# Layout of the gate products, order of the key ranking and start of the gating in a mixture-of-experts stage

### What does this kernel compute?

```
q = (h @ w_query).reshape(t, 8, 2, 128)
scores = einsum('thcd,hcnd->thcn', q, sub_keys)          # 128 keys per half
top_s, top_i = top_k(scores, 16)
cand_s = top_s[..., 0, :, None] + top_s[..., 1, None, :]   # 16 x 16
cand_i = top_i[..., 0, :, None] * 128 + top_i[..., 1, None, :]
best_s, pos = top_k(cand_s, 16)
gate = softmax(best_s)
act = gelu(einsum('td,thkd->thk', h, expert_u[idx]))
y = einsum('thk,thkd->td', gate * act, expert_v[idx])
```

### Which lines change?

The gate products (`first_gated`, `second_gated`) and the copy of the second half go through their data with tokens innermost (runs of four tokens) where they had the expert half j innermost; the copy scales by 1/GATE_UP, so that `second_gated` is a plain product. `hotg` is stored as two pairs of tokens, made by two instructions where it was one of four adjacent tokens. The two candidate rankings come after all eight groups of key scores. The constants set when the steps come, in u tiles.

```diff
-KEYS_AFTER = {1: 2, 3: 3, 5: 4, 7: 5, 18: 6, 20: 7}
-EXP_AT, IDS_AT, GATES_AT = 33, 35, 37
+KEYS_AFTER = {1: 2, 2: 3, 3: 4, 4: 5, 6: 6, 7: 7}
+EXP_AT, IDS_AT, GATES_AT = 28, 31, 33
@@
-        hotg = sb("hotg", [2, 2, P, 4], F16)
+        hotg = sb("hotg", [2, 2, 2, P, 2], F16)
@@ gate_tokens
-                        last = mm(ps[:, i * P:(i + 1) * P], hot1[:, e % 2, :, i], hotg[:, e % 2, part, :, i],
+                        last = mm(ps[:, i * P:(i + 1) * P], hot1[:, e % 2, :, i], hotg[:, e % 2, part, i // 2, :, i % 2],
@@ second_gates
-                nc.scalar.copy(gput[:, e % 2, :].rearrange("p (t j) -> p t j", t=4),
-                               banks[2 + e % 2][:, :].rearrange("p (t j) -> p t j", t=4)[:, :, HD:P]
-                               ).then_inc(s_gcp, 1)
+                nc.scalar.mul(gput[:, e % 2, :].rearrange("p (j t) -> p j t", t=4),
+                              banks[2 + e % 2][:, :].rearrange("p (t j) -> p j t", t=4)[:, HD:P, :],
+                              1.0 / GATE_UP).then_inc(s_gcp, 1)
@@ ranking
                     wait_read(dve, name)
+            for tb in range(TB):
                 link(nc.vector.tensor_copy(idx1f[:, tb, :, :].rearrange("p a b -> p (a b)"), idx1[:, tb, :]))
@@ one_hots
-                tt(hotg[:, b, :, :, :], hot2[:, b, :, :].unsqueeze(1).to_broadcast([P, 2, P, 4]),
-                   gates[:, :, t:t + 4].unsqueeze(2).to_broadcast([P, 2, P, 4]), ALU.mult).then_inc(s_oh, 1)
+                for part in range(2):
+                    ins = tt(hotg[:, b, part], hot2[:, b, :, :].rearrange("p n (a i) -> p a n i", a=2),
+                             gates[:, part, t:t + 4].rearrange("p (a i) -> p a i", a=2).unsqueeze(2).to_broadcast(
+                                 [P, 2, P, 2]), ALU.mult)
+                ins.then_inc(s_oh, 1)
@@ first_gated
-                w = half_weights(0)[:, 4 * e:4 * e + 4, :]
-                g = banks[2 + e % 2][:, :].rearrange("p (t j) -> p t j", t=4)[:, :, 0:HD]
+                w = area[1].rearrange("p (j t) -> p j t", t=T)[:, :, 4 * e:4 * e + 4]
+                g = banks[2 + e % 2][:, :].rearrange("p (t j) -> p j t", t=4)[:, 0:HD, :]
                 stt(w, g, 1.0 / GATE_UP, w, ALU.mult, ALU.mult).then_inc(s_gdr, 1)
@@ second_gated
-                w = half_weights(1)[:, 8 * k:8 * k + 8, :]
-                g = gget[:, k % FETCH, :].rearrange("p (t j) -> p t j", t=8)
-                stt(w, g, 1.0 / GATE_UP, w, ALU.mult, ALU.mult).then_inc(s_gd2, 1)
+                w = area[0].rearrange("p (j t) -> p j t", t=T)[:, :, 8 * k:8 * k + 8].rearrange(
+                    "p j (g t) -> p j g t", g=2)
+                g = gget[:, k % FETCH, :].rearrange("p (g j t) -> p j g t", g=2, t=4)
+                tt(w, w, g, ALU.mult).then_inc(s_gd2, 1)
```

More of the change, by code:

```diff
@@ L626, in quarter @@
             return ring[:, n % RING, r * 512:(r + 1) * 512]
-        def half_weights(half):
-            return area[1 - half].rearrange("p (j t) -> p t j", t=T)
         NORMS = ["h1", "mem", "post1", "h2", "post2", "h3", "h4"]
```

### What does the profiler show before the change?

One profiled execution on the slowest core, in us unless ns is written; L12 is line 12 of the kernel. 1 busy time (PEld: TensorE's weight loads), 2 busy tenths in 40 slices (PEclk: granted clock), 3 DMA queues, 4 the chain that ended last, 5 costly groups with the idle time before them and its releaser, 6 DMA issues.

```text
span 1586.2 us, 22733 instructions
## 1 busy us (share of the span) xinstructions
PE 1469.2 (93%) x8952; PEld 1270.3 (80%) x8952; DVE 899.1 (57%) x1507; ACT 742.8 (47%) x1356; POOL 945.8 (60%) x665
## 2 busy tenths in 40 slices
PE   5898998999997699979998989999999999999998
PEld 2685667699885698658998989999998777788886
DVE  4645884346312687452597492977764787832222
ACT  2442112555544566344544545444444554555554
POOL 0640001367765354145799899766675998986775
PEclk9895555999999899989999999999999999999999
DMA  9342342444554232023544545455555666555552
GB/s 385 122 159 106 107 177 87 148 163 169 186 186 159 80 133 107 27 97 143 199 174 160 186 160 186 163 173 170 173 173 199 215 226 228 212 194 186 190 199 90
DMA packets 48298, 261.65 MB, mean 165 GB/s; under 512 B 5440, under 2 KB 14016, under 8 KB 19008
## 3 DMA queue, kind: packets, MB, share of 16 engines
q1 hardware_dynamic: 37984, 249.58, 44.1%
q10 hardware_dynamic: 10208, 10.63, 1.9%
HBM read 250.75 MB, written 9.44 MB: 164 GB/s over the span
## 4 chain that ended last, share of the span: by engine, by line
PE 72%; DVE 12%; PEld 6%; ACT 3%; POOL 3%; issue 2%; PEldq 1%; DMA 1%; DVEq 0%; SPq 0%; ACTq 0%
PE bank L703 31%; PE bank L1301 22%; PE bank L735 16%; PEld bank L735 6%; POOL v_lo L1786 2%; PE bank L1080 1%; DVE arena L1901 1%; DMA ring<-w_dram 1%; ACT arena L1357 1%; DVE ada L1901 1%; DVE arena L2338 1%; DVE x L1878 1%; PE bank L832 1%; POOL v_lo L1778 0%; DVE arena L2475 0%
## 5 line engine op out<-in xcount | busy, mean ns | idle before, releaser
L1786 POOL TENSOR_TENSOR v_lo<-ring,v_hi 128x512 fp32r<-128x512 f32 x448 | 652.1, 1470 | 162.1 <-ACT v_hi L1716 151.7
L1778 POOL TENSOR_TENSOR v_lo<-ring,d_hi 128x512 fp32r<-128x512 f32 x213 | 293.5, 1387 | 467.5 <-ACT d_hi L1399 399.0
L1716 ACT CAST v_hi<-ring 128x512 fp32r<-128x512 f32 x512 | 317.5, 621 | 395.2 <-PE bank L703 223.5
L703 PE MATMUL bank<-hT_hi,v_hi 128*128 128x256 f32 x1024 | 292.8, 286 | 8.7 <-POOL v_lo L1786 8.7
L703 PE MATMUL bank<-hT_lo,v_hi 128*128 128x256 f32 x1024 | 287.8, 281 | 0.0
L703 PE MATMUL bank<-hT_hi,v_lo 128*128 128x256 f32 x1024 | 286.2, 279 | 0.0
L1399 ACT CAST d_hi<-ring 128x512 fp32r<-128x512 f32 x236 | 144.0, 620 | 183.7 <-PE bank L735 145.1
L1301 PE MATMUL bank<-v_hi,mix_hi 128*128 128x512 f32 x512 | 207.3, 405 | 6.4 <-DVE mix_lo L2480 6.4
L1301 PE MATMUL bank<-v_hi,mix_lo 128*128 128x512 f32 x512 | 202.1, 395 | 0.0
L703 PEld LDWEIGHTS bank<-hT_hi,v_hi 128*128 128x128 f32 x1024 | 193.9, 189 | 10.2 <-POOL v_lo L1786 8.2
L1301 PE MATMUL bank<-v_lo,mix_hi 128*128 128x512 f32 x512 | 200.4, 391 | 0.0
(11 more groups left out here) (316 smaller groups left out, 2460.4 us busy)
## 6 DMA issues: line engine op xcount, KB each, us to landing
ring<-w_dram SPq DMA_DIRECT2D x228, 1024.0 KB, 4.8
gate_dram<-gput ACTq DMA_DIRECT2D x64, 128.0 KB, 2.5
gget<-gate_dram SPq DMA_DIRECT2D x32, 256.0 KB, 4.2
x<-x_dram SPq DMA_DIRECT2D x1, 1024.0 KB, 5.6
arena<-mem_dram ACTq DMA_DIRECT2D x1, 1024.0 KB, 12.6
out_dram<-x SPq DMA_DIRECT2D x1, 1024.0 KB, 4.0
arena<-const_dram ACTq DMA_DIRECT2D x1, 884.0 KB, 8.8
arena<-vec_dram ACTq DMA_DIRECT2D x1, 144.0 KB, 4.6
```

The lines of the kernel that those rows point to most:

```text
L703: return nc.tensor.matmul(out_, lhsT, rhs, start=start, stop=stop)
L1716: nc.scalar.copy(v_hi[:, r, :], quarter(at, r)).then_inc(s_vhi, 1)
L1778: nc.gpsimd.tensor_tensor(v_lo[:, r, :], dense_quarter(d, r), d_hi[:, r, :], ALU.subtract).then_inc(s_dpl, 1)
L1786: nc.gpsimd.tensor_tensor(v_lo[:, r, :], quarter(at, r), v_hi[:, r, :], ALU.subtract).then_inc(s_plo, 1)
```

### How long did it take before?

| | before |
|---|---|
| median of three runs | 1588.87 us |
| the profiled execution | 1588.08 us, span 1586.2 us |
| TensorE busy | 1469.2 us (93%) |
| VectorE busy | 899.1 us (57%) |
| GpSimd busy | 945.8 us (60%) |
| ScalarE busy | 742.8 us (47%) |
| mean granted TensorE clock | 0.931 |
| chain that ended last: TensorE | 72% of the span |
| one conversion `v_hi` on ScalarE (L1716) | 622 ns, mean from 1000 us on |
| eight weight loads of one gate group (L703) | 0.82 us |
| gate matmuls (L703, `bank<-hotg,hot`) from 1000 us on | 69.0 us busy, 496 of them |
| one key group ranked (L2385 to L2389), 849.25 us on | 6.9 us for four rankings |

### What happened to the run time?

Change in run time: -1.0%.

The kernel after took 1573.11 us, the median of four runs (1567.56 to 1576.24); before, on the same chip, 1588.92 us. The ratio is 0.9899 with a 95% interval from 0.9881 to 0.9918, 15.8 us less by the medians. The profiled executions took 1576.24 and 1588.08 us, with spans of 1574.4 and 1586.2 us.

What follows compares the result with a forecast made beforehand. TensorE was taken to bound both stages, except where a longer VectorE chain paced the first 30 v tiles. Gains of 12 + 1 + 5 = 18 us gave 1571 us, range 1552 to 1581.

Steps and rivals of the forecast that it cites:

- a chain of a conversion, a low part, a product and the low weights: First 30 v tiles: ScalarE 0.62, then VectorE 0.85, 2.43 and 1.79 us; 5.7 us a tile, falling to 5.1.
- The 5.39: V tiles after the gate products: TensorE's time in us for a tile of 24 matmuls, from 89 in 20 us.
- The size of the v tiles' gain: V tiles: 10.6 us from some 28 tiles giving away 0.38 each, another 2 from one tile; together about 12.
- the tile with two products: V tile near 1304 us: TensorE idled 2.2 us at granted clock 0.91; should give back another 2 us.
- the neighbour: V tiles: instruction of the same shape, used to size the changed gate product at 1.8 us at most.
- The gate matmuls: U tiles: eight take 0.82 us; half the stride could give 10 to 25 us, 4 chances in 10, counted 5.
- VectorE hidden in the u tiles: U tiles' gating: VectorE needs about 3.1 us a group against about 3.8 us available, so it stays hidden.
- The two instructions for the gated one-hots: U tiles, VectorE: replace a single 0.73 us instruction, perhaps 1.2 us together.
- 12, 1 and 5 us: Gains summed to 18 us: v tiles 12, start of the gating 1, faster gate matmuls 5.
- The rival that ended at 1595 us: U tiles: one-hot instructions 1.1 us each beside GpSimd, 64 groups lose 19 us against 13 won; slower given 0.07.
- The earlier start: U tiles: ranking earlier only moves hidden work and gives 1 us at the start of the gating.

### Why was the prediction right, and where one of its steps missed?

The main cause of the measured gain is the gate product in the v tiles. With the products and the copy changed alone the kernel took 1575.2 us, 12.0 of the 15.8 us, and its v tiles took 353.5 us where they had taken 365.3; the remaining changes together brought the other 3.8 by the medians, which is not clear of noise. The prediction said 1571 us (1552 to 1581) and the measurement is 1573.1.

- **What bounded the v tiles.** The prediction named a chain of a conversion, a low part, a product and the low weights, 5.7 us against the 5.39 us that TensorE needs. That held: with the product at 0.69 us in place of 2.43, the tiles come every 5.50 us and VectorE idles 3.60 us in each. The 5.39 came from counting 89 matmuls in 20 us; such a count takes in the matmuls that only partly lie in the stretch. By their starts they come every 0.229 us, 5.50 us for 24, and so do VectorE's starts in each tile.
- **The size of the v tiles' gain.** It was put at 12 us, 10.6 for some 28 tiles that each give away 0.38 us and 2 for the tile with two products, and measured 11.8 us (365.3 to 353.4). That the total fits is luck: TensorE's and VectorE's starts before show some 18 tiles at 5.77 us, which is 4.9 us over 5.50. The tile with two products gave 4.0 us, 2.4 of waiting and 1.6 of eight matmuls that started 0.43 us apart behind it, at a granted clock of 0.66. Another wait near 1240 us gave 1.2 us, and the first v tile, where fewer matmuls run at that slow pace, 1.2 us.
- **The price of the product.** It was bounded by the neighbour at 1.8 us and is 0.69: none of the 32 products was longer than 0.69 us, and the low weights beside them fell from 1.68 us on average to 0.75, so they mostly miss GpSimd's instructions. GpSimd's own low parts in that stretch fell from 1.86 to 1.39 us. With a plain product in the old order the kernel took 1586.3 us and the product 1.28 us alone, so the order of the elements did it, not the operation. The Trainium skill, "SBUF — State Buffer", section "SBUF: two separate sides", has consecutive accesses to one 16-byte line at full rate, with two of them in a line enough, and a penalty for each access that crosses to a new line; the trace agrees, with 1.28 us for single fp32 elements 1 KB apart and 0.69 us for four in a row.
- **The gate matmuls.** The prediction gave 4 chances in 10 that pairs make them faster, and counted 5 us. They are: eight take 0.47 us where they took 0.87, 25.6 us in 64 groups. In two kernels where VectorE was relieved (one leaves out most of GpSimd's low parts during the gating, the other the low part of the gates) this came out nearly in full, with u tiles of 421.0 and 422.5 us against 446.9.
- **VectorE hidden in the u tiles.** This is the step that failed: "at about 3.1 us a group it stays hidden". Its four lines have 3.96 us of durations a group where they had 2.86, and a pace of 3.75 us by the starts. VectorE is busy 195 of 200 us, and TensorE, at 198.5 of 200 us before, drops to 185.3. The two instructions for the gated one-hots were put at 1.2 us together and took 1.53. The two comparisons that make the one-hots were put at no change and went from 1.34 to 2.10 us; the first product fell from 0.76 to 0.41. The extra time is in waiting. Four instructions a group read two SBUF operands, and in the rows those that meet a low part on GpSimd last until its end. With GpSimd's low parts cut to 16 columns (the rest of them left out), the same four take 0.43 us where they took 0.76 to 1.10, and the kernel 1550.9 us. With one of the four left out, the one for the low part of the gates, the kernel took 1552.6 us. The Trainium skill, "SBUF — State Buffer", the same section, describes an exclusive lock on a port pair for a whole instruction, taken by whichever starts first of a GpSimd operation and a VectorE operation with two SBUF inputs, the latter only against a GpSimd operation that reads SBUF, as the low parts do; the traces agree, with 0.33 us in GpSimd's pauses and up to 1.44 beside it, and `first_gated`, whose other operand is in PSUM, never slowed (0.42 us at most).
- **The sum.** The prediction added 12, 1 and 5 us. The v tiles gave 11.8, and the u tiles, put at 6, gave 1.6 in the traces. There two misses nearly cancel, which is luck: 25.6 us won on TensorE, about 24 lost to VectorE. The rival that ended at 1595 us had VectorE at 4.1 us a group against 3.8 for TensorE. Measured, TensorE alone would start a group every 3.71 us with four tokens side by side and every 3.30 us with pairs, and with VectorE as the bound a group starts every 3.63 us (by the starts of the first product; 3.75 us with the first one-hots counted in). So VectorE costs nothing that was there before, but takes nearly all of what the pairs win, and that gain the rival left out.
- **The earlier start.** The prediction gave it 1 us. With the ranking order and the starts of before and all else changed the kernel took 1578.2 us, 5.1 more, and its u tiles 3.8 us more. With four adjacent tokens in place of pairs the new schedule brought nothing (1578.9 us against 1575.2 for the products and the copy alone; where those 3.7 us went was not traced, the u tiles show 1.3 of them). So it pays only where VectorE is the bound, and little, since a gating spread over 31 tiles in place of 27 meets 124 of GpSimd's instructions in place of 108.

### What carries over to other kernels?

A saving on the engine that bounds a stage is worth no more than the slack of the next one: count for that engine the waits at a shared port, not only the instructions' own time. An instruction with two SBUF operands on VectorE beside a busy GpSimd should be priced at its long form unless the profile shows that it falls into the pauses. On VectorE, put the dimension that is contiguous in memory innermost, even if a run is only four elements long.

### What did the runs show of the hardware?

- A matmul whose moving operand is 128 columns of fp16 runs faster with 4 bytes from column to column than with 8: eight of them in 0.47 us against 0.87, with the stationary operand's layout, at 8 bytes, unchanged. By the rule on 16-byte lines that the Trainium skill states in "SBUF — State Buffer", section "SBUF: two separate sides", both steps would run at full rate, with two and four columns in a line; for the moving operand the measurement decides against that. Whether 2 bytes would be faster still was not tried.
- A PSUM operand read at a step of 512 bytes costs VectorE and ScalarE little. `first_gated` with it takes 0.33 us for 256 elements from its start to the next, while an instruction of 512 elements with every operand in sequence takes 0.61. The scaled copy on ScalarE takes 0.380 us with it and 0.377 in the old order.
- A full VectorE beside GpSimd has no fixed pace: 3.48 us for the same group with 1.69 of GpSimd's instructions in it, 3.75 with 1.94. By an estimate from the durations of these kernels and of the one with short low parts, each of GpSimd's instructions made it wait about 0.97 us.
- A wait of TensorE's can cost more than itself: behind a gap of 2.59 us between two starts in the v tiles before, at a granted clock of 0.66, eight matmuls started 0.43 us apart instead of 0.23, 1.6 us more. Behind a gap of 2.02 us, in the kernel with a plain product in the old order, none did.
